# New costs in the planner that orders the attention stages of an eight-core encoder kernel

## The chip, the cores and the metric

The kernel runs on one Trainium2 chip, as one program on all 8 cores. Each core computes one batch element; no core talks to another. The metric is the device time of the slowest core, in microseconds (us); three runs of the kernel before are shown, with their median.

## What is computed

A trunk of four layers over 2048 rows of 1024 channels. Layers 0 and 1 are gated MLPs with spatial mixing. Layers 2 and 3 are stick-breaking attention with 8 heads of 128 channels, whose keys and values are computed once and shared. After each mixer an embedding, gated by the stream, is added. The part that the change touches, cut from the reference:

```python
for i in range(S // Q_BLOCK):
    z = jnp.einsum('bthd,bshd->bhts', qb, kb) * scale
    log_beta = jnp.where(causal, jax.nn.log_sigmoid(z), -jnp.inf)
    log_1m = jnp.where(causal, jax.nn.log_sigmoid(-z), 0.0)
    suffix = lax.cumsum(log_1m, axis=3, reverse=True) - log_1m
    a = jnp.exp(log_beta + suffix)
    outs.append(jnp.einsum('bhts,bshd->bthd', a, vb))
...
mix = (o * jax.nn.silu(gate)) @ b_w_out[j]
h = h + mix
h = h + jax.nn.sigmoid(h @ ple_gate_w[i]) * (p[i] @ ple_w[i])
```

## The kernel before, in words

**Before the attention.** Four phases of the gated MLP (two layers, two halves of 1024 rows each), then a short phase for keys and values. Their order is written out by hand, and the change leaves it alone. They end some 1184 us into the span.

**The attention** has eight stages, b = 0 to 7: layer 2 + b // 4, and group b % 4 of 512 query rows. The rows are reversed, so group 0 has four key blocks of 512 columns to look at, group 1 three, group 2 two and group 3 one. A head of a stage is therefore 16, 12, 8 or 4 units (`attention_units`). A unit u is 128 query rows by one key block; a block on the diagonal is narrower for the later rows, with 512, 384, 256 and 128 columns. Each unit goes through a fixed chain:

- `S` (TensorE, L919): one score product into one of four PSUM banks. It needs the bank of unit u-4 to have been scanned.
- `keep` (ScalarE, L1133): the sigmoid, in place.
- `remain` (VectorE, L1371, L1374, L1378): the running product along the keys, a scan.
- `share` (GpSimd, L1576): the difference of neighbours, which are the attention weights, to bf16.
- `turn` (SyncE, L1628 and L1632): a DMA transpose from SBUF to SBUF for two units. Where they lie on the diagonal it is two DMAs for the second pair (L1628). `AT_ALL` holds three groups of four units.
- `V` (TensorE, L939): for four units at once, four products with the values, in two pieces of two. It needs both transposes of its group to have landed. V n belongs to the units 4n to 4n+3.

After the last V of a head, `og` (VectorE, L1391) multiplies by the gate, and frees the one PSUM bank in which V sums.

Around these chains go the other products, as filler on TensorE: `q` and `g` (L957, queries and gate of a head, two pieces of four products each; ScalarE copies them at L1140, L1147 and L1148, GpSimd makes `sg` at L1589), `out` (L972, the output product of the stage before), `gate` and `pin` (L986, L999, the embedding), and for the norms `ms` (L737) and `bc` (L745). VectorE has `bh` (L1397), `bmul` (L1403), `hn` (L1204, the normed stream, eight pieces for each stage), `diag` (L1178) and `eps` (L1171). GpSimd has `hple` (L1581) and `add` (L1485). SyncE also issues the loads of weights (L1645), each of which waits (L1643) until its slot has been read. `hn` n makes the input of stage n - 12; its buffer is the one that the `gate` products of stage n - 14 read, so hn 16, for stage 4, can't start before the last `gate` of stage 2, and that runs late in stage 3.

**What sets the order.** `schedule` (from L262) is a list scheduler that runs when the kernel is built. Each operation has an engine, a cost `dur`, what it comes after, and a `rank`. An operation may start on another engine `lag` after its predecessor has ended, which is HOP (0.25) by default, FAR (0.8) for a few, LANDED (5.0) for a load, and TURNED for a transpose, whose own cost on SyncE is 1.25. At each step the planner takes the operation that can start earliest in its own clock. Between those that can start at the same time on TensorE it takes the lowest rank: S has -2000, V -1000, ms and bc -900, the second pieces of fillers about -500, and first pieces their nominal time. First pieces are held back until a set unit's S (`since`). The planner's costs leave no trace on the chip but one: **the order of the instructions on each engine**. Every engine then works its list strictly in that order and waits where the semaphores say.

```python
if pick is None or t < pick[0] - 1e-9 or (t <= pick[0] + 1e-9 and score < pick[1]):
    pick = (t, score, k)
```

The loops over `order["PE"]`, `order["ACT"]`, `order["DVE"]`, `order["POOL"]` and `order["SP"]` near the end of each engine's program write the lists out.

Of the kernel before, what the change touches and what calls it, by code (L numbers as in the profile page):

```python
# [261 lines left out]
def schedule(units):  # L262
# [19 lines left out]
        last_u[x["b"], x["hd"]] = x["u"]  # L282

    ops = {}
    HOP, FAR, TURNED, LANDED = 0.25, 0.8, 5.0, 5.0

    def op(key, engine, dur, *after, rank=0.0, lag=HOP, bank=None, frees=None, since=None):
        ops[key] = dict(engine=engine, dur=dur, after=[a for a in after if a is not None], rank=rank, lag=lag, bank=bank,
# [25 lines left out]
            nominal["lv", 0, 2 * vc + h] = late(vc, 0) - 1.0  # L314
    for hd in range(N_HEADS):
        t = nominal["lk", 0, hd]
        op(("lk", 0, hd), "PE", 1.9, ("load", "LK", 0, hd // 2), ("lk", 0, hd - 1) if hd else None, rank=t, bank="take", since=by(t))
        op(("lkc", 0, hd), "ACT", 0.6, ("lk", 0, hd), rank=0.2, frees=("lk", 0, hd))
    for vc in range(2):
        for i in range(8):  # L320
            t = late(vc, i)
            op(("lv", vc, i, 0), "PE", 0.95, ("load", "LV", 0, 2 * vc), ("load", "LV", 0, 2 * vc + 1),
               ("lv", vc, i - 1, 1) if i else ("lv", 0, 7, 1) if vc else None, rank=t + 3.0, bank="take",
               since=by(t))
            op(("lv", vc, i, 1), "PE", 0.95, ("lv", vc, i, 0), rank=t - 500.0, lag=FAR)
            op(("lvc", vc, i), "ACT", 0.6, ("lv", vc, i, 1), rank=0.2, frees=("lv", vc, i, 0))
    for x in units:
        u, b, hd, ii = x["u"], x["b"], x["hd"], x["ii"]
        op(("S", u), "PE", 0.25 * wide(x), ("remain", u - Z_RING) if u >= Z_RING else None,
           ("qcopy", b, hd) if x["first"] and ii == 0 else None,  # L330
           ("lkc", 0, hd) if b == 0 and x["j"] == 3 else None, rank=-2000.0)
        op(("keep", u), "ACT", 0.15 + 0.44 * wide(x), ("S", u), rank=-50.0)
        op(("remain", u), "DVE", scan(x), ("keep", u), ("share", u - 4) if u >= 4 else None, rank=0.8)
        m = u // 2
        op(("share", u), "POOL", 0.21 + 0.85 * wide(x), ("remain", u), ("one", b, hd) if x["diag"] else None,
           ("turn", m - AA_PAIRS) if u % 2 == 0 and m >= AA_PAIRS else None, rank=0.0)
        if u % 2 == 1:
            n = u // 4
            op(("turn", m), "SP", 1.25, ("share", u), ("V", n - AT_RING, 1) if n >= AT_RING else None, lag=TURNED)
        if ii == 3:  # L340
            n = u // 4
            for h in range(2):
                before = (b, hd - 1) if hd else (b - 1, 7)
                op(("V", n, h), "PE", 0.5 * wide(x) if x["diag"] else 0.5, ("turn", 2 * n), ("turn", 2 * n + 1),
                   ("V", n, 0) if h else None, ("lvc", hd // 4, x["j"] * 4 - 5) if b == 0 and x["j"] > 1 else None, ("og",) + before if x["first"] and before[0] >= 0 else None, rank=-1000.0)
    for b in B_PHASES:
        for hd in range(N_HEADS):
            u0, u1, m = first_u[b, hd], last_u[b, hd], b * 8 + hd
            op(("one", b, hd), "POOL", 0.1, ("share", u0 - 1) if u0 else None, rank=-1.0)
            ready = ("hn", NB0 + b, 7) if b else None  # L350
            two = (b, hd - 2) if hd > 1 else (b - 1, hd + 6)
            for k, dur in (("q", 1.0), ("g", 1.0)):
                free = ("S", last_u[two]) if k == "q" and m >= 2 else ("og", (m - 3) // 8, (m - 3) % 8) if k == "g" and m >= 3 else None
                rank = nominal[k, b, hd]
                op((k, b, hd, 0), "PE", dur, ready, ("load", "QG", b, hd), free, rank=rank, bank="take", since=by(rank))
                op((k, b, hd, 1), "PE", dur, (k, b, hd, 0), rank=rank - 500.0, lag=FAR, bank=(k, b, hd, 0))
            op(("qcopy", b, hd), "ACT", 0.6, ("q", b, hd, 1), rank=0.0, frees=("q", b, hd, 0))
            op(("gsig", b, hd), "ACT", 1.2, ("g", b, hd, 1), ("sg", (m - 1) // 8, (m - 1) % 8) if m else None,
               rank=0.3, frees=("g", b, hd, 0))
            op(("sg", b, hd), "POOL", 1.25, ("gsig", b, hd), ("og", (m - 3) // 8, (m - 3) % 8) if m >= 3 else None, rank=0.6)  # L360
            op(("og", b, hd), "DVE", 0.68, ("V", u1 // 4, 1), ("sg", b, hd), ("lv", 1, 3, 1) if m == 2 else None,
               ("out", (m - OG_RING) // 8, 7, 1) if m >= OG_RING else None, rank=0.6)
        for d in range(8):
            rank = nominal["out", b, d]
            dur = [0.25 * len(r) for r in parts_of("out", b)]
            op(("out", b, d, 0), "PE", dur[0], ("og", b, 6 if b == 7 else 7), ("load", "BO", b, d // 2), rank=rank,
               bank="take", since=by(rank) if b < 7 else None)
            op(("out", b, d, 1), "PE", dur[1], ("out", b, d, 0), ("og", b, 7), rank=rank - 500.0, lag=FAR if b < 7 else HOP)
            op(("bh", b, d), "DVE", 0.7, ("out", b, d, 1), rank=0.7, frees=("out", b, d, 0))
            op(("cast", b, d), "ACT", 0.65, ("bh", b, d), rank=0.4)  # L370
            rank = nominal["gate", b, d]
            op(("gate", b, d, 0), "PE", 1.0, ("cast", b, 7), ("load", "PL", b, d), rank=rank, bank="take",
               since=by(rank) if b < 7 else None)
            op(("gate", b, d, 1), "PE", 1.0, ("gate", b, d, 0), rank=rank - 500.0, lag=FAR if b < 7 else HOP)
# [1325 lines left out]
```

How the kernel before makes its waits and increments, by code:

```python
    def tensor_program():  # L714
# [3 lines left out]
        def take(b):  # L718
            if b in free:
                pe.wait_ge(*free.pop(b))
# [8 lines left out]
        def weights(key):  # L729
            pe.wait_ge(*at(f"ring{slot_of[key]}" if key[1] == "a" else f"bring{slot_of[key]}", key))
            return slot_ap[slot_of[key]]
# [1 line left out]
        def mean_square(n, b):  # L733
            pe.wait_ge(*added(n, 7))
            for i in range(4):
                i_ = pe.matmul(PS[b][:, i:i + 1], lhsT=sums_of(n)[0][:, i * 128:(i + 1) * 128], rhs=ONESF[:, 0:1], start=True,
                               stop=True)
                if i == 3:
                    i_.then_inc(*done("ms_acc", n))
# [1 line left out]
        def spread(n, b):  # L742
            pe.wait_ge(*at("dg_made", n))
            pe.matmul(PS[b][:, :], lhsT=ONESF, rhs=spread_of(n)[0], start=True, stop=True).then_inc(*done("bc_acc", n))
# [1 line left out]
        def norm_bit(x):  # L747
            if x[0] == "ms":
                b = next_bank("ms", x[1])
                mean_square(x[1], b)
                free[b] = at("eps_made", x[1])
            elif x[0] == "bc":
                b = next_bank("bc", x[1])
                spread(x[1], b)
                free[b] = at("rsb_made", x[1])
        pe.wait_ge(*at("cstf"))
        for p in A_PHASES:
            ht = HT4[p % 2]
            bits = norm_bits(p)
# [3 lines left out]
                    b = next_bank("v", p, c, ii)  # L764
                    if p > 0 and c == 0 and ii % 4 == 0:
                        pe.wait_ge(*at("hn_made", 2 * p + ii // 4, 7))
                    for k in range(8):
```

## Time and profile before

| | us |
|---|---|
| median of 3 runs | 2187.24 (2186.98 to 2187.72) |
| the profiled execution | 2183.27 |
| span of its slowest core (of all cores 2172.9 to 2182.2) | 2182.2 |
| VectorE busy, whole span | 1559.0 (71%) |
| TensorE busy, whole span | 1999.0 (92%) |
| GpSimd busy, whole span | 1021.4 (47%) |

Busy time is that of the instructions in the trace. Matmuls are pipelined, so a matmul's row can overlap the next one's; where instructions stand back to back, the distance of their starts is the better cost. Idle time of an engine matters only where it is that engine, or the chain through it, that the end waits for. All rows are of core 5, the slowest of the profiled execution.

### The profile page before, as it was taken

What the parts mean: (1) busy time and instruction counts of PE and PEld (TensorE: products, weight loads), DVE (VectorE), ACT (ScalarE), POOL (GpSimd) and SP (SyncE); (2) the same over time, 40 slices, a digit from 0 to 9 for tenths busy, and PEclk for the clock granted to TensorE, in tenths of its full rate; (3) what the DMA queues carried; (4) which work ended last, traced back from release to release, by engine and by line L of the source; (5) the groups of instructions that cost most, each with busy time, mean ns of one, the idle gap of its engine ahead of it and who ended that gap; (6) DMA issues with size and microseconds to landing.
All of it is one profiled execution on the core that took longest, in us unless ns stands there. A gap on an engine that the chain in (4) does not pass through costs nothing.

```text
span 2182.2 us, 36537 instructions; the slowest of 8 cores (2172.9 to 2182.2 us)
## 1 busy us (share of the span) xinstructions
PE 1999.0 (92%) x9428; PEld 897.0 (41%) x9428; DVE 1559.0 (71%) x2140; ACT 874.1 (40%) x1631; POOL 1021.4 (47%) x1200
## 2 busy tenths in 40 slices
PE   6999999999999999999999977889896877989896
PEld 2444444544444444444444432334342323334343
DVE  4777355873568735676456899999757999989666
ACT  3342033420334203432043654545444655556442
POOL 3231002310023100321002887888867899899861
PEclk9999999999999999999999998999998998989998
DMA  7689554995548945589455887888765787789774
GB/s 149 152 126 135 73 82 78 135 125 76 89 84 132 129 67 88 89 124 129 63 83 111 160 168 140 160 165 174 151 162 116 158 164 145 152 164 193 157 201 144
DMA packets 360309, 283.29 MB, mean 130 GB/s; under 512 B 306352, under 2 KB 308656, under 8 KB 358832
## 3 DMA queue, kind: packets, MB, share of 16 engines
q1 hardware_dynamic: 330112, 166.97, 35.3%
q0 software_dynamic: 30000, 113.98, 34.9%
q8 instruction: 88, 1.44, 0.3%
q14 instruction: 109, 0.89, 0.2%
HBM read 313.06 MB, written 33.55 MB: 159 GB/s over the span
## 4 chain that ended last, share of the span: by engine, by line
PE 66%; DVE 12%; issue 8%; POOL 5%; DMA 4%; ACT 3%; SPq 1%; DVEq 0%; POOLq 0%; ACTq 0%
PE ps L770 9%; PE ps L811 9%; PE ps L805 9%; PE ps L829 9%; PE ps L957 6%; PE ps L842 5%; PE ps L919 3%; PE ps L986 3%; DVE BP L1374 3%; POOL HTO L1576 3%; PE ps L972 2%; PE ps L939 2%; DVE BP L1378 2%; PE ps L863 2%; DMA AT_ALL<-MISC 2%
## 5 line engine op out<-in xcount | busy, mean ns | idle before, releaser
L1576 POOL TENSOR_TENSOR HTO<-BP 128x512 bf16<-128x512 f32 (+1 forms) x480 | 428.0, 908 | 128.3 <-DVE BP L1371 82.6
L1457 POOL DMA_DIRECT2D RING<-wts x172 | 94.2, 549 | 792.9 <-PE ps L811 209.0
L1133 ACT ACTIVATE ps<-ps 128x512 f32<-128x512 f32 (+3 forms) x640 | 319.1, 520 | 285.4 <-PE ps L919 282.6
L1374 DVE TENSOR_TENSOR_SCAN BP<-ps,BP,CST 128x512 f32<-128x512 f32 x256 | 313.4, 1266 | 24.6 <-POOL HTO L1576 18.1
L919 PE MATMUL ps<-XK,MISC 128*128 128x512 bf16 (+3 forms) x640 | 208.6, 358 | 94.6 <-DVE BP L1374 55.7
L957 PE MATMUL ps<-HTA,RING 128*128 128x512 bf16 x1024 | 266.0, 396 | 6.5 <-DVE HTA L1204 5.4
L1371 DVE TENSOR_TENSOR_SCAN BP<-ps,CST 128x512 f32<-128x512 f32 (+3 forms) x256 | 195.4, 805 | 61.3 <-ACT ps L1133 57.9
L829 PE MATMUL ps<-XK,RING 128*128 128x512 bf16 x1024 | 223.0, 379 | 3.0 <-DVE XK L1314 2.6
L939 PE MATMUL ps<-AT_ALL,GV 128*128 128x512 bf16 (+3 forms) x640 | 160.0, 366 | 31.6 <-DMA AT_ALL<-MISC 16.6
L1485 POOL TENSOR_TENSOR SQQ<-SQQ 128x512 f32<-128x512 f32 x105 | 135.3, 1289 | 95.7 <-ACT SQQ L1055 94.5
L1106 ACT ACTIVATE SI<-ps 128x512 f32<-128x512 f32 x64 | 38.2, 597 | 328.2 <-PE ps L842 326.4
L1277 DVE BATCH_NORM_STATS2 MISC<-GV 128x6 f32<-128x512 bf16 x128 | 87.9, 692 | 102.0 <-ACT GV L1082 101.9
L919 PEld LDWEIGHTS ps<-XK,MISC 128*128 128x128 bf16 x640 | 63.0, 98 | 235.9 <-issue 197.4
L1378 DVE TENSOR_TENSOR_SCAN BP<-ps,BP,CST 128x512 f32<-128x512 f32 x128 | 156.2, 1263 | 1.1 <-ACT ps L1133 1.1
L1576 POOL TENSOR_TENSOR MISC<-BP 128x512 bf16<-128x512 f32 (+2 forms) x160 | 147.7, 932 | 16.8 <-DVE BP L1374 13.6
L829 PEld LDWEIGHTS ps<-XK,RING 128*128 128x128 bf16 x1024 | 99.7, 98 | 124.5 <-issue 6.7
L957 PEld LDWEIGHTS ps<-HTA,RING 128*128 128x128 bf16 x1024 | 99.0, 101 | 125.8 <-issue 29.9
L1321 DVE SCALAR_TENSOR_TENSOR MISC<-SI,ps 128x512 bf16<-128x512 f32 x128 | 87.4, 683 | 76.9 <-ACT SI L1096 76.4
L1091 ACT ACTIVATE MISC<-ps 128x512 bf16<-128x512 f32 x128 | 76.1, 594 | 142.1 <-PE ps L805 81.8
L1337 DVE TENSOR_TENSOR H<-H,ps 128x512 f32<-128x512 f32 x64 | 44.0, 687 | 123.6 <-PE ps L829 123.6
L1055 ACT ACTIVATE SQQ<-H 128x512 f32<-128x512 f32 x144 | 90.0, 630 | 102.7 <-POOL SQQ L1485 85.5
L972 PE MATMUL ps<-HTO,RING 128*128 128x512 bf16 x512 | 125.4, 381 | 1.1 <-DVE H L1397 0.4
(126 smaller groups left out, 3257.2 us busy)
## 6 DMA issues: line engine op xcount, KB each, us to landing
RING<-wts POOLq DMA_DIRECT2D x140, 512.0 KB, 7.0
RING<-wb SPq DMA_DIRECT2D x104, 512.0 KB, 4.4
wb<-wts POOLq DMA_DIRECT2D x48, 512.0 KB, 11.0
RING<-wb SPq DMA_DIRECT2D x61, 320.0 KB, 3.8
RING<-wts POOLq DMA_DIRECT2D x32, 320.0 KB, 4.3
y<-H SPq DMA_DIRECT2D x32, 256.0 KB, 2.6
AT_ALL<-HTO SPq DMA_TRANSPOSE x288, 3.2
H<-x SPq DMA_DIRECT2D x8, 512.0 KB, 16.6
```

The source lines that it names most:

```text
L770: i_ = pe.matmul(PS[b][:, :], lhsT=(ht if p else XR4)[:, ii // 4, k, (ii % 4) * 128:(ii % 4 + 1) * 128], rhs=wv[k // 4][:, k % 4, :], star ...
L805: i_ = pe.matmul(PS[b][:, :], lhsT=w3[:, k, 0:128], rhs=ht[:, st, k, :], start=k == 0, stop=k == 7)
L811: i_ = pe.matmul(PS[b][:, :], lhsT=w3[:, k, 128:256], rhs=ht[:, st, k, :], start=k == 0, stop=k == 7)
L829: i_ = pe.matmul(PS[b][:, :], lhsT=w3[:, k, :], rhs=X3[:, k, st * 512:(st + 1) * 512], start=k == 0, stop=k == 15, skip_group_check=True)
L919: pe.matmul(PS[z][:, x["c0"]:], lhsT=QT[x["hd"] % 2][:, x["ii"] * 128:(x["ii"] + 1) * 128], rhs=KT3[:, x["hd"], x["j"] * 512 + x["c0"]:(x[ ...
L939: i_ = pe.matmul(PS[O_BANK][:, 0:ni * 128], lhsT=V3[:, x["j"] * 4 + kb, x["hd"] * 128:(x["hd"] + 1) * 128], rhs=AT4[n % AT_RING][:, 0:ni, ...
L957: i_ = pe.matmul(PS[pb][:, :], lhsT=w3[:, kk, c0:c0 + 128], rhs=HTB[:, b % 2, kk, :], start=kk == 0, stop=kk == 7, skip_group_check=True)
L1133: act.activation(out=z, in_=z, func=AF.Sigmoid, scale=-float(SCALE)).then_inc(*done("sn_made", u))
L1371: dve.tensor_tensor_scan(out=P3[:, ii, c0 + 1:513], data0=PS[u % Z_RING][:, c0:], data1=MASK[:, 0:512 - c0], initial=1.0, op0=ALU.mult, op ...
L1374: dve.tensor_tensor_scan(out=P3[:, ii, 0:512][:, ::-1], data0=PS[u % Z_RING][:, :], data1=MASK, initial=P3[:, ii, 512:513], op0=ALU.mult, ...
L1378: dve.tensor_tensor_scan(out=P3[:, ii, 1:513], data0=PS[u % Z_RING][:, :], data1=MASK, initial=P3[:, ii, 0:1], op0=ALU.mult, op1=ALU.bypass) \
L1576: pool.tensor_tensor(out=AA[u % (2 * AA_PAIRS)][:, c0:], in0=before, in1=left, op=ALU.subtract).then_inc(*done("a_made", u))
```

## The change

Only numbers in `schedule` change: TURNED from 5.0 to 6.0, TensorE's pieces to 0.225 for each 512-column product (before 0.25), the two norm products `ms` and `bc` to 1.0 and 1.1 (before 1.9 and 2.1), VectorE's `og`, `bh` and `bmul` to 0.62 (before 0.68, 0.7 and 0.68), `hn` to 0.68 (before 0.8), GpSimd's `sg` to 1.27 (before 1.25). The costs of `keep`, `remain`, `share`, of the transposes' issue, the loads' landing, and the nominal times and stage lengths (`PHASE_LENGTH`) stay. No instruction is added or taken away; on the chip only the order of instructions on the engines, and with it the slots and banks that the planner hands out, can differ.

```diff
-    HOP, FAR, TURNED, LANDED = 0.25, 0.8, 5.0, 5.0
+    HOP, FAR, TURNED, LANDED = 0.25, 0.8, 6.0, 5.0
...
-        op(("lk", 0, hd), "PE", 1.9, ...
+        op(("lk", 0, hd), "PE", 1.8, ...
-            op(("lv", vc, i, 0), "PE", 0.95, ...
+            op(("lv", vc, i, 0), "PE", 0.9, ...
-        op(("S", u), "PE", 0.25 * wide(x), ...
+        op(("S", u), "PE", 0.225 * wide(x), ...
-                op(("V", n, h), "PE", 0.5 * wide(x) if x["diag"] else 0.5, ...
+                op(("V", n, h), "PE", 0.45 * wide(x) if x["diag"] else 0.45, ...
-            for k, dur in (("q", 1.0), ("g", 1.0)):
+            for k, dur in (("q", 0.9), ("g", 0.9)):
-            op(("sg", b, hd), "POOL", 1.25, ...
-            op(("og", b, hd), "DVE", 0.68, ...
+            op(("sg", b, hd), "POOL", 1.27, ...
+            op(("og", b, hd), "DVE", 0.62, ...
-            dur = [0.25 * len(r) for r in parts_of("out", b)]
+            dur = [0.225 * len(r) for r in parts_of("out", b)]
-            op(("bh", b, d), "DVE", 0.7, ...
+            op(("bh", b, d), "DVE", 0.62, ...
-            op(("gate", b, d, 0), "PE", 1.0, ...
+            op(("gate", b, d, 0), "PE", 0.9, ...
-            op(("pin", b, d), "PE", 0.5, ...
+            op(("pin", b, d), "PE", 0.45, ...
-            op(("bmul", b, d), "DVE", 0.68, ...
+            op(("bmul", b, d), "DVE", 0.62, ...
-            op(("hn", n, k), "DVE", 0.8, ...
+            op(("hn", n, k), "DVE", 0.68, ...
-            op(("ms", n), "PE", 1.9, ...
+            op(("ms", n), "PE", 1.0, ...
-        op(("bc", n), "PE", 2.1, ...
+        op(("bc", n), "PE", 1.1, ...
```

## Rows read from the trace of the kernel before

**Rows 1.** Windows, one for each stage b = 0 to 7, and the tail.
```profile
core 5: us, PE busy (x) PEld busy (x) DVE busy (x) ACT busy (x) POOL busy (x), PEclk, DMA share, GB/s
1187.00:1343.00 156.00, 131.55 (x552) 52.29 (x550) 145.79 (x144) 90.88 (x178) 129.14 (x142) 0.93 0.76 151
1343.00:1471.00 128.00, 110.05 (x474) 44.55 (x474) 120.94 (x131) 69.07 (x135) 111.10 (x124) 0.95 0.83 161
1471.00:1571.00 100.00, 88.80 (x405) 38.69 (x403) 82.53 (x98) 53.29 (x109) 82.25 (x94) 0.95 0.86 167
1571.00:1654.00 83.00, 72.63 (x350) 33.90 (x347) 45.91 (x67) 37.80 (x81) 53.55 (x65) 0.94 0.60 146
1654.00:1816.00 162.00, 125.02 (x523) 48.29 (x523) 157.33 (x159) 92.64 (x179) 146.08 (x157) 0.95 0.73 148
1816.00:1948.00 132.00, 113.40 (x481) 46.21 (x482) 122.88 (x133) 73.67 (x144) 120.05 (x132) 0.92 0.79 159
1948.00:2056.00 108.00, 93.53 (x427) 41.05 (x425) 90.01 (x109) 59.30 (x119) 95.89 (x109) 0.94 0.85 176
2056.00:2118.00 62.00, 60.10 (x297) 28.36 (x296) 40.09 (x58) 32.16 (x69) 42.58 (x54) 1.00 0.71 190
2118.00:2182.00 64.00, 45.29 (x199) 20.94 (x197) 37.83 (x59) 20.53 (x36) 16.44 (x16) 0.85 0.52 146
```
**Rows 2.** Groups by line of the attention: TensorE's score products and value products.
```profile
L919 PE MATMUL ps<-XK,MISC 128*128 128x512 bf16 (+3 forms) x640 | 208.6, 358 | 94.6 <-DVE BP L1374 55.7 <-DVE BP L1378 19.3 <-DVE BP L1371 17.3
L939 PE MATMUL ps<-AT_ALL,GV 128*128 128x512 bf16 (+3 forms) x640 | 160.0, 366 | 31.6 <-DMA AT_ALL<-MISC 16.6 <-DMA AT_ALL<-HTO 11.9 <-DVE HTO L1391 1.0
```
**Rows 3.** One tile, AT_ALL: who waited for the transposes, and their landing.
```profile
  PE ps L939: 28.5, 15
...
DMA to landing us min/median/max: 2.3/3.2/7.9
```
**Rows 4.** Timeline of TensorE, late in stage 2 (start, duration, what, [idle before]).
```profile
1535.01 0.38 PE L919 MATMUL ps<-XK,MISC 128*128 128x512 bf16 x1
1537.16 0.70 PE L939 MATMUL ps<-AT_ALL,GV 128*128 128x512 bf16 x4 [1.77 <-DMA AT_ALL<-HTO]
...
1540.29 1.89 PE L986 MATMUL ps<-HTA,RING 128*128 128x512 bf16 x8
1542.02 0.59 PE L999 MATMUL ps<-WP,RING 128*128 128x512 bf16 x2
1543.37 1.02 PE L939 MATMUL ps<-AT_ALL,GV 128*128 128x512 bf16 x4 [0.75 <-DMA AT_ALL<-MISC]
```
**Rows 5.** Timeline of TensorE, stage 3, stage 6 and the step into stage 7.
```profile
1589.50 0.70 PE L939 MATMUL ps<-AT_ALL,GV 128*128 128x512 bf16 x4 [0.73 <-DMA AT_ALL<-MISC]
...
1980.36 1.02 PE L939 MATMUL ps<-AT_ALL,GV 128*128 128x512 bf16 x4 [1.30 <-DMA AT_ALL<-MISC]
...
2051.01 1.87 PE L939 MATMUL ps<-AT_ALL,GV 128*128 128x512 bf16 x4 [0.50 <-DMA AT_ALL<-MISC]
```
**Rows 6.** Timeline around the step from stage 3 into stage 4.
```profile
1640.02 2.40 SPq L1628 DMA_TRANSPOSE AT_ALL<-MISC  x2
1640.12 4.03 DVE L1204 SCALAR_TENSOR_TENSOR HTA<-H,VEC,ps 128x512 bf16<-128x512 f32 x6
...
1646.87 1.22 PE L939 MATMUL ps<-AT_ALL,GV 128*128 128x512 bf16 x4 [8.42 <-DMA AT_ALL<-MISC]
...
1647.89 5.33 PE L957 MATMUL ps<-HTA,RING 128*128 128x512 bf16 x16
...
1654.28 2.97 DVE L1371 TENSOR_TENSOR_SCAN BP<-ps,CST 128x512 f32<-128x512 f32 x4 [5.25 <-ACT ps L1133]
```
**Rows 7.** Windows before, in and after that step.
```profile
1632.00:1639.00 7.00, 6.45 (x31) 2.94 (x29) 4.97 (x8) 4.42 (x10) 4.32 (x5) 1.00 0.73 225
1639.00:1651.00 12.00, 4.13 (x12) 1.69 (x13) 5.84 (x9) 2.21 (x4) 8.04 (x9) 0.59 0.68 96
```
**Rows 8.** Timeline of TensorE and VectorE in the tail.
```profile
2133.97 1.02 PE L737 MATMUL ps<-CSTF,SQQ 128*128 128x1 f32 x8
2136.59 1.22 PE L939 MATMUL ps<-AT_ALL,GV 128*128 128x512 bf16 x4 [1.60 <-DMA AT_ALL<-MISC]
2137.61 4.10 PE L972 MATMUL ps<-HTO,RING 128*128 128x512 bf16 x14
...
2140.52 4.87 DVE L1397 TENSOR_TENSOR H<-H,ps 128x512 f32<-128x512 f32 x8 [1.17 <-PE ps L972]
```
**Rows 9.** Waits of SyncE's queue in the attention: us in total, times, longest.
```profile
SPq L1643 <- PE ps L957: 48.0, 17, 10.2
...
SPq L1643 <- PE ps L972: 14.6, 7, 8.9
SPq L1643 <- PE ps L999: 12.9, 14, 2.9
```

More of the change, by code:

```diff
@@ L316, in schedule @@
         t = nominal["lk", 0, hd]
-        op(("lk", 0, hd), "PE", 1.9, ("load", "LK", 0, hd // 2), ("lk", 0, hd - 1) if hd else None, rank=t, bank="take", since=by(t))
+        op(("lk", 0, hd), "PE", 1.8, ("load", "LK", 0, hd // 2), ("lk", 0, hd - 1) if hd else None, rank=t, bank="take", since=by(t))
         op(("lkc", 0, hd), "ACT", 0.6, ("lk", 0, hd), rank=0.2, frees=("lk", 0, hd))
@@ L321, in schedule @@
             t = late(vc, i)
-            op(("lv", vc, i, 0), "PE", 0.95, ("load", "LV", 0, 2 * vc), ("load", "LV", 0, 2 * vc + 1),
+            op(("lv", vc, i, 0), "PE", 0.9, ("load", "LV", 0, 2 * vc), ("load", "LV", 0, 2 * vc + 1),
                ("lv", vc, i - 1, 1) if i else ("lv", 0, 7, 1) if vc else None, rank=t + 3.0, bank="take",
                since=by(t))
-            op(("lv", vc, i, 1), "PE", 0.95, ("lv", vc, i, 0), rank=t - 500.0, lag=FAR)
+            op(("lv", vc, i, 1), "PE", 0.9, ("lv", vc, i, 0), rank=t - 500.0, lag=FAR)
             op(("lvc", vc, i), "ACT", 0.6, ("lv", vc, i, 1), rank=0.2, frees=("lv", vc, i, 0))
@@ L328, in schedule @@
         u, b, hd, ii = x["u"], x["b"], x["hd"], x["ii"]
-        op(("S", u), "PE", 0.25 * wide(x), ("remain", u - Z_RING) if u >= Z_RING else None,
+        op(("S", u), "PE", 0.225 * wide(x), ("remain", u - Z_RING) if u >= Z_RING else None,
            ("qcopy", b, hd) if x["first"] and ii == 0 else None,
@@ L343, in schedule @@
                 before = (b, hd - 1) if hd else (b - 1, 7)
-                op(("V", n, h), "PE", 0.5 * wide(x) if x["diag"] else 0.5, ("turn", 2 * n), ("turn", 2 * n + 1),
+                op(("V", n, h), "PE", 0.45 * wide(x) if x["diag"] else 0.45, ("turn", 2 * n), ("turn", 2 * n + 1),
                    ("V", n, 0) if h else None, ("lvc", hd // 4, x["j"] * 4 - 5) if b == 0 and x["j"] > 1 else None, ("og",) + before if x["first"] and before[0] >= 0 else None, rank=-1000.0)
@@ L359, in schedule @@
                rank=0.3, frees=("g", b, hd, 0))
-            op(("sg", b, hd), "POOL", 1.25, ("gsig", b, hd), ("og", (m - 3) // 8, (m - 3) % 8) if m >= 3 else None, rank=0.6)
-            op(("og", b, hd), "DVE", 0.68, ("V", u1 // 4, 1), ("sg", b, hd), ("lv", 1, 3, 1) if m == 2 else None,
+            op(("sg", b, hd), "POOL", 1.27, ("gsig", b, hd), ("og", (m - 3) // 8, (m - 3) % 8) if m >= 3 else None, rank=0.6)
+            op(("og", b, hd), "DVE", 0.62, ("V", u1 // 4, 1), ("sg", b, hd), ("lv", 1, 3, 1) if m == 2 else None,
                ("out", (m - OG_RING) // 8, 7, 1) if m >= OG_RING else None, rank=0.6)
@@ L368, in schedule @@
             op(("out", b, d, 1), "PE", dur[1], ("out", b, d, 0), ("og", b, 7), rank=rank - 500.0, lag=FAR if b < 7 else HOP)
-            op(("bh", b, d), "DVE", 0.7, ("out", b, d, 1), rank=0.7, frees=("out", b, d, 0))
+            op(("bh", b, d), "DVE", 0.62, ("out", b, d, 1), rank=0.7, frees=("out", b, d, 0))
             op(("cast", b, d), "ACT", 0.65, ("bh", b, d), rank=0.4)
             rank = nominal["gate", b, d]
-            op(("gate", b, d, 0), "PE", 1.0, ("cast", b, 7), ("load", "PL", b, d), rank=rank, bank="take",
+            op(("gate", b, d, 0), "PE", 0.9, ("cast", b, 7), ("load", "PL", b, d), rank=rank, bank="take",
                since=by(rank) if b < 7 else None)
-            op(("gate", b, d, 1), "PE", 1.0, ("gate", b, d, 0), rank=rank - 500.0, lag=FAR if b < 7 else HOP)
+            op(("gate", b, d, 1), "PE", 0.9, ("gate", b, d, 0), rank=rank - 500.0, lag=FAR if b < 7 else HOP)
             m = b * 8 + d - 2
@@ L377, in schedule @@
             op(("esig", b, d), "ACT", 0.6, ("gate", b, d, 1), last, rank=0.3, frees=("gate", b, d, 0))
-            op(("pin", b, d), "PE", 0.5, ("gate", b, d, 1), ("embed", b), rank=rank - 400.0, bank="take",
+            op(("pin", b, d), "PE", 0.45, ("gate", b, d, 1), ("embed", b), rank=rank - 400.0, bank="take",
                lag=FAR if b < 7 else HOP)
-            op(("bmul", b, d), "DVE", 0.68, ("esig", b, d), ("pin", b, d), rank=0.6, frees=("pin", b, d))
+            op(("bmul", b, d), "DVE", 0.62, ("esig", b, d), ("pin", b, d), rank=0.6, frees=("pin", b, d))
             op(("hple", b, d), "POOL" if b < 7 else "DVE", 1.31 if b < 7 else 0.7, ("bmul", b, d), rank=0.6)
@@ L397, in schedule @@
                     op(("add", n, k), "POOL" if n < NF0 + 3 else "DVE", 1.31 if n < NF0 + 3 else 0.75, ("sq", n, k), rank=0.9)
-            op(("hn", n, k), "DVE", 0.8, ("bc", n), clear, unread, ("hn", n, k - 1) if k else None,
+            op(("hn", n, k), "DVE", 0.68, ("bc", n), clear, unread, ("hn", n, k - 1) if k else None,
                ("bh", 7, 7) if n == NF0 + 2 else None, rank=0.9,
@@ L405, in schedule @@
         else:
-            op(("ms", n), "PE", 1.9, ("add", n, 7), rank=-900.0, bank="take")
+            op(("ms", n), "PE", 1.0, ("add", n, 7), rank=-900.0, bank="take")
             op(("eps", n), "DVE", 0.16, ("ms", n), ("diag", o) if o else None, rank=0.2, frees=("ms", n))
@@ L409, in schedule @@
             op(("diag", n), "DVE", 1.26, ("pow", n), rank=0.2)
-        op(("bc", n), "PE", 2.1, ("diag", n), clear, unread, rank=-900.0, bank="take")
+        op(("bc", n), "PE", 1.1, ("diag", n), clear, unread, rank=-900.0, bank="take")
     chains = [[("S", u) for u in range(n_u)], [("keep", u) for u in range(n_u)], [("remain", u) for u in range(n_u)],
```

## The prediction

> **What bounds the kernel now.** I read the stages first, by windows [rows 1]. The attention takes some 995 of the 2182.2 us of the span; what comes before it keeps its order, so all of the effect must lie in those nine windows. Two kinds of stage stand out. In stages 0, 1, 4 and 5 VectorE is busy for 145.79 of 156, 120.94 of 128, 157.33 of 162 and 122.88 of 132 us: its scans set the pace, and it idles for only 10 + 7 + 5 + 9 = 31 us. In stages 2, 3, 6 and 7 (100, 83, 108 and 62 us) it idles for 17, 37, 18 and 22 us, and TensorE, with all its filler, sets the pace.
>
> Then I read the groups by line for what TensorE waits for [rows 2]. The score products wait 94.6 us for scans. Most of that lies in the stages where VectorE sets the pace, and costs nothing. The value products (V) wait 31.6 us, of which 28.5 us, in 15 waits, for a transpose to land [rows 3]. Such a wait costs time where TensorE sets the pace and another product stands ready behind it. The timelines [rows 4 to 6, 8] tell which of the 15 are of that sort.
>
> **What the planner gets wrong.** It plans a piece of four products as 1.0 us. In the trace eight products start at 1540.29 and their successor at 1542.02, 1.73 for two pieces, or 0.865 each [rows 4]. The new cost of 0.9 is nearer, and leaves 4% for slow stretches of the clock (granted 0.92 to 0.95 in most stages [rows 1]). On VectorE six pieces of hn take 4.03 us, 0.67 each [rows 6] (planned 0.8, now 0.68), and eight of bh 4.87 us, 0.61 each [rows 8] (0.7, now 0.62). The norm product ms starts its eight small matmuls at 2133.97 and lasts 1.02 [rows 8] (1.9, now 1.0). So TensorE runs ahead of its plan and comes to V before the transpose has landed. Both the shorter pieces and TURNED push V behind more filler.
>
> **Part by part.**
>
> Step A, the step from stage 3 into stage 4. Rows 6 show it whole. The last hn of stage 4's input ends at 1640.12 + 4.03 = 1644.15, and q of stage 4 could start. But V 79 stands ahead of it in TensorE's list and waits 8.42 us for its transpose, until 1646.87; q starts at 1647.89, and VectorE's first scan of stage 4 at 1654.28, after 5.25 us of idling. The planner put V 79 first by a hair. From the start of bc 16, its rules give q ready after 2.1 + 0.25 + 8 x 0.8 + 0.68 (one bmul between) + 0.25 = 9.68. The last share of V 79's units ends, in its clock for the kernel before, 2.95 after that start, which gives V ready after 2.95 + 0.25 + 1.25 + 5.0 = 9.45. (These are sums over the planner's list, no times of the chip.) With the new numbers q is ready after 1.1 + 0.25 + 8 x 0.68 + 0.62 + 0.25 = 7.66 and V after 10.45: the order turns round, with 2.8 to spare. Then q starts at about 1644.4, 3.5 us earlier than 1647.89, and all behind it moves, as stage 4 is one where VectorE sets the pace. I take 3.5; the ends are 0 (if something else then comes last) and 5.25, VectorE's whole idle time there.
>
> The clock: in 1639 to 1651 TensorE was granted 0.59, against 1.00 just before, after it had run dry at 1638.5 [rows 6, 7]. Sixteen products at 1647.89 took 5.33 us where eight take 1.73 at full clock [rows 4, 6]. The new order still runs dry there for some 6 us, so q will be slow again; I count nothing for the clock.
>
> Step B, V waits inside stages where TensorE sets the pace, with filler behind: 1.77 and 0.75 us in stage 2 [rows 4], 0.73 in stage 3, 1.30 in stage 6 and 0.50 at the step into stage 7 [rows 5], 5.05 in sum. TensorE's shorter costs and the longer lag let a filler piece of 0.865 or more go ahead. The ends are 0 and 5.05; I take 4.5, since V 67 (the 0.75) came so late that one piece may not cover it. Two large waits stay: 4.8 us ahead of stage 3 and 4.0 ahead of stage 7. They are part of the 28.5 us [rows 3], but there TensorE has nothing else, and the hn pieces end after V.
>
> Step C, the tail. After ms at 2133.97, V 159 waits 1.60 us, and the seven products of the last out column but one come behind it, in the row of 14 [rows 8]. The planner now sees V 159 ready 1.0 later and the six columns before it shorter by 6 x 0.175, so that column (1.58) fits ahead. It fills the wait; V starts perhaps 0.3 later, and og behind it takes its own time. I take 1.0, between 0 and 1.6.
>
> Step D, what is given back. SyncE's queue is worked in order, and a load that waits for its slot holds back the transposes behind it: 48.0 + 14.6 + 12.9 = 75.5 us in 38 waits now [rows 9]. The planner will believe that slots come free 10% sooner and place loads further ahead. No row shows what that adds to a transpose that matters. The lower end is a gain of 1 (other places get better), the upper end 38 waits of 0.25, or 9.5. I take 1.0, since V now leaves a microsecond more room.
>
> The costs of og, bmul and sg, and of the early keys and values (lk, lv), I put at 0: they shift places by hundredths in stages with filler or idle time behind them; without that cover one misplaced piece costs 0.62 to 0.87. No instruction or DMA is added.
>
> The sum is 3.5 + 4.5 + 1.0 - 1.0 = 8.0 us. The profiled execution took 2183.27, 1.1 over its span and 4.0 below the median of 2187.24. Against the median the forecast is **2179.2 us**, 0.37% less.
>
> **A rule against the change.** The transposes land 3.2 us after their issue in the median, 2.3 at best, 7.9 at worst [rows 3]. The planner counts 5.0 after the 1.25 of the issue, and now 6.0, so it already plans V later than the typical transpose needs.
>
> The Trainium skill, "DMA: Bandwidth & Descriptors", section "Anatomy of one DMA", gives about 2.0 us of fixed cost plus the bytes over 436 GB/s, measured on the GpSimd-issued path. By that, as an estimate, a 256 KB transpose lands in 2.6 us and TURNED should have gone down, not up. The trace agrees for the fastest ones, at 2.3, and not for those that V waited for. That is the first rival.
>
> **Rivals.** 1. *V planned too late.* In stages 3 and 7 a head is a single group of four units, 16 heads in all. If each V goes behind one more filler piece, og and the g product that reuses its buffers three heads on come later by 0.865 each, at most 16 x 0.865 = 13.8 us. With step A kept it gives 2187.2 + 13.8 - 3.5 = 2197.5; for half of the heads 2190.6. It decides against the change from 5 heads on (3.5 / 0.865), if the others of my steps fail. For it: VectorE idles for 22 and 37 us in these stages [rows 1]. Against: TensorE has 60.10 of 62 us busy in stage 7, so a V put later only changes places with other work. Chance 0.13.
>
> 2. *SyncE's queue.* Step D at its upper end, 9.5, with A gone because the transposes of the next heads are late: 2187.2 + 9.5 - 5.5 (B and C) = 2191.2, and somewhat more if loads and transposes collide. Chance 0.07.
>
> 3. *The waits only move.* The planner's list is greedy, so each earlier choice shifts all later ones. For every V that gets its room another may lose it, and the gap ahead of stage 4 may fill with another wait. Then between 0 and 4 us are left: 2185. For it: 31 us is all that VectorE idles in four of the stages, and the big gaps are chains, not bad places. Chance 0.26.
>
> 4. *More than that.* The truer costs also help the scans start sooner in stages 0, 1, 4 and 5. A third of VectorE's 31 us of idling there, about 10, on top of 8: 2169. Chance 0.09.
>
> **How the numbers follow.** The forecast case, 8 us with its parts between 4.4 and 14, has 0.45. About 0.2% (4.4 us) is what a measurement of this kernel can tell from no change. Faster by more than that are the forecast and rival 4, and a sliver of rival 3: 0.55. Within it: most of rival 3 and the milder half-heads case of rival 1: 0.27. Slower: the rest of rivals 1 and 2, 0.18. The range goes from rival 4's 2169 to 2195, which takes in rival 2 and rival 1 for some 12 heads.
>
> **What would show it.** In the profile after: the first scan of stage 4 stands close to 1650 instead of 1654.28, counted from an equal start, with four L957 pieces before L939, not behind it. V's waits for transposes fall from 28.5 to some 20 us. In the tail one L972 column stands ahead of the last L939. The four stages that VectorE paces keep their lengths within 2 us each. Wrong would be: SyncE's waits for slots well above 75.5 us with V waits that grow; longer stages 3 and 7 with og late; or V waits that fall while the stage lengths stay.

## The result, and the profile after

The ratio of the kernel after to the one before is **0.9971**, 95% interval 0.9958 to 0.9985: 0.29% faster, about 6.3 us of 2187.9. Forecast was 0.37%, 8 us. Of ten executions of each kernel, four of the kernel after were over 7% slower, with a lower granted clock on the four cores of one die; they are left out, as are such executions in every ratio below.

Windows of the kernel after, core 4, its slowest (2177.3 us), one for each stage and one pair for the last. They answer to [rows 1]:

```profile
1190.00:1344.00 154.00, 131.10 (x554) 53.45 (x552) 147.96 (x145) 91.55 (x179) 130.57 (x143) 0.93 0.77 153
1344.00:1471.00 127.00, 108.47 (x470) 44.82 (x470) 120.40 (x129) 67.47 (x133) 108.87 (x123) 0.96 0.80 159
1471.00:1569.00 98.00, 87.43 (x411) 39.93 (x410) 82.60 (x98) 54.28 (x111) 82.59 (x95) 0.95 0.84 173
1569.00:1648.00 79.00, 71.92 (x347) 33.58 (x345) 45.84 (x67) 38.08 (x83) 53.47 (x65) 0.96 0.63 155
1648.00:1822.00 174.00, 133.21 (x537) 52.90 (x538) 160.79 (x163) 93.35 (x180) 151.36 (x161) 0.89 0.69 141
1822.00:1950.00 128.00, 110.44 (x472) 45.59 (x473) 120.47 (x129) 72.12 (x142) 115.94 (x128) 0.95 0.78 157
1950.00:2055.00 105.00, 91.25 (x426) 41.30 (x425) 89.06 (x110) 58.88 (x118) 96.45 (x108) 0.93 0.81 183
2055.00:2113.00 58.00, 57.64 (x288) 27.48 (x286) 40.18 (x59) 30.92 (x67) 40.98 (x52) 1.00 0.77 196
2113.00:2178.00 65.00, 45.15 (x205) 20.43 (x203) 37.35 (x59) 21.23 (x37) 17.61 (x18) 0.89 0.51 149
```

The eye should stop at the fifth row. Stage 4 takes 174 us where it took 162 between rounded cuts, with much the same VectorE work (160.79 us busy, before 157.33) and a lower clock on TensorE (0.89, before 0.95).

To compare kernels without rounding I take the start of each stage's first scan (the 1st, 129th, 225th, 289th and so on of the 640 scans), the start of the last scan, and the end, on each of the 8 cores of one profiled execution, and the median of each difference:

```
stage            0      1      2      3      4      5      6      7    tail   sum of medians
before        156.3  126.0   97.8   81.7  165.9  130.1  107.9   67.5   57.2   990.4
after         153.1  127.4   96.7   79.1  174.1  127.5  104.7   64.4   58.1   985.1
difference     -3.2   +1.4   -1.1   -2.6   +8.2   -2.6   -3.2   -3.1   +0.9    -5.3
```

So a net 5 us is what is left of 15.8 us won in six stages and 10.5 lost in two and the tail. The forecast had neither of the two large numbers. Each row comes from one execution. Between executions of the kernel before that count for the ratios, the median of the eight cores' spans scatters by some 1.5 us (standard deviation over 19 of them), so a difference of 1 us in the sum says little.

The step from stage 3 into stage 4 in the timeline of the kernel after, which answers to [rows 6]:

```profile
1635.97 4.03 DVE L1204 SCALAR_TENSOR_TENSOR HTA<-H,VEC,ps 128x512 bf16<-128x512 f32 x6
...
1640.25 5.90 PE L957 MATMUL ps<-HTA,RING 128*128 128x512 bf16 x16 [5.95 <-DVE HTA L1204]
...
1645.98 0.71 PE L919 MATMUL ps<-XK,MISC 128*128 128x512 bf16 x4
...
1646.53 0.71 PE L939 MATMUL ps<-AT_ALL,GV 128*128 128x512 bf16 x4
1647.48 0.69 DVE L1391 TENSOR_TENSOR HTO<-ps,MISC 128x512 bf16<-128x512 f32 x1 [7.48 <-PE ps L939]
...
1648.09 2.96 DVE L1371 TENSOR_TENSOR_SCAN BP<-ps,CST 128x512 f32<-128x512 f32 x4
```

q follows the last hn within 0.25 us, g comes right behind q, and V 79 (L939) stands behind them and behind the first four scores. From the end of the last hn to the first scan it is 8.1 us here, where core 5 of before had 10.1. Over the eight cores the medians are 7.8 and 9.1.

TensorE's waits for transposes, in the kernel after (us in total, times, longest), against 28.5 in 15 [rows 3]; and SyncE's waits for slots, against 75.5 in 38 [rows 9]:

```profile
PE ps L939 <- DMA AT_ALL<-HTO: 7.3, 2, 6.9
PE ps L939 <- DMA AT_ALL<-MISC: 6.3, 3, 3.8
```

```profile
SPq L1643 <- PE ps L957: 49.8, 29, 7.9
SPq L1643 <- PE ps L999: 30.1, 24, 2.6
...
SPq L1643 <- PE ps L972: 18.0, 11, 7.7
...
SPq L1643 <- PE ps L902: 1.7, 1, 1.7
SPq L1643 <- PE ps L888: 1.7, 1, 1.7
```

Both moved as the prediction's steps B and D have it: V's waits to 13.6 us in 5, the slots' to 101.3 in 66. These are two single cores. Over all eight, V's waits go from 22.3 to 28.5 us before (median 26.2) to 12.1 to 15.0 after (12.9). The experiments ask whether either is what the time followed. Where they give V's waits, it is for the slowest core of the profiled execution.

### The profile page after: what moved, and what is told of

Read it like the earlier page. It is cut to its first block, busy times and chain, and to the rows that moved or that the text cites. A ratio compares the mean times of both kernels' runs of the same rounds, so it can differ in the third digit from the quotient of the medians.

```text
span 2177.3 us, 36537 instructions; the slowest of 8 cores (2168.4 to 2177.3 us)
## 1 busy us (share of the span) xinstructions
PE 1995.3 (92%) x9428; PEld 902.2 (41%) x9428; DVE 1559.5 (72%) x2140; ACT 872.4 (40%) x1631; POOL 1021.9 (47%) x1200
## 4 chain that ended last, share of the span: by engine, by line
PE 69%; DVE 12%; issue 8%; POOL 5%; DMA 3%; ACT 2%; DVEq 0%; SPq 0%; POOLq 0%; ACTq 0%
PE ps L770 9%; PE ps L805 9%; PE ps L811 9%; PE ps L829 9%; PE ps L957 8%; PE ps L842 5%; PE ps L972 3%; PE ps L986 3%; PE ps L919 3%; DVE BP L1374 3%; POOL HTO L1576 3%; PE ps L939 3%; DVE BP L1378 2%; PE ps L863 1%; DVE BP L1371 1%
## 5 line engine op out<-in xcount | busy, mean ns | idle before, releaser
L1374 DVE TENSOR_TENSOR_SCAN BP<-ps,BP,CST 128x512 f32<-128x512 f32 x256 | 313.0, 1265 | 29.2 <-POOL HTO L1576 22.1
L939 PE MATMUL ps<-AT_ALL,GV 128*128 128x512 bf16 (+3 forms) x640 | 157.4, 362 | 17.6 <-DMA AT_ALL<-HTO 7.3
```

Of the source, the lines that this page charges most:

```text
L939: i_ = pe.matmul(PS[O_BANK][:, 0:ni * 128], lhsT=V3[:, x["j"] * 4 + kb, x["hd"] * 128:(x["hd"] + 1) * 128], rhs=AT4[n % AT_RING][:, 0:ni, ...
L1374: dve.tensor_tensor_scan(out=P3[:, ii, 0:512][:, ::-1], data0=PS[u % Z_RING][:, :], data1=MASK, initial=P3[:, ii, 512:513], op0=ALU.mult, ...
```

## The experiments

All are whole kernels. The stage lengths below are medians over 8 cores of one profiled execution, worked out as above; the ratios are to the kernel before, run on the same chip.

**TURNED alone.**

```diff
-    HOP, FAR, TURNED, LANDED = 0.25, 0.8, 5.0, 5.0
+    HOP, FAR, TURNED, LANDED = 0.25, 0.8, 6.0, 5.0
```

> Of the change only TURNED is 6.0; all other costs are those of before. Theory 1, that of the prediction (the room for V is what pays, and the longer lag gives it): V's waits for transposes fall from 28.5 us to below 20, q of stage 4 goes ahead of V 79, stage 4 begins about 2 us nearer to the end of stage 3, and the time falls by 3 us or more, to 2184.5 or less against 2187.5. Theory 2 (the truer costs pay, and the longer lag only makes the planner hold back shares on GpSimd whose buffer it believes still in flight, which lengthens the stages that VectorE paces): V's waits fall as well, but stage 4 grows by some 6 to 9 us as it did with the whole change (from 165.3 to 174.4 between first scans), and the time does not fall: between no change and 8 us slower.

Measured 1.0042 (1.0029 to 1.0056): slower by 9 us. V's waits fell, to 20.4 us in 11. Its waits in the view of waits, and that of og behind it:

```profile
DVE HTO L1391 <- PE ps L939: 41.8, 19, 8.3
PE ps L939 <- DMA AT_ALL<-HTO: 10.6, 4, 5.0
PE ps L939 <- DMA AT_ALL<-MISC: 9.8, 7, 3.2
```

og now waits 41.8 us for V, where it waited 26.2 before, so part of the wait may have gone on to the next engine. But it waits 33.2 us in the kernel after, which is faster, so this wait does not tell the loss either. Stage 4 took 172.8, stage 2 99.3, the tail 59.2. Theory 1 is refuted for TURNED alone.

**All costs without TURNED.** The diff shown ahead of the prediction, less its first line.

> All of the change but TURNED, which stays at 5.0. Theory 1: V still comes too early, its waits stay near 28 us, and of the 4 to 6 us of the whole change less than half is left: 2185 or more against 2187.5. Theory 2: the stages that TensorE paces shorten as with the whole change (2, 3, 6 and 7 by 2 to 4 us each), stage 4 does not grow (at most 168 us between first scans), and the time falls further than with the whole change: by 8 to 14 us, to 2174 to 2180.

Measured 0.9964 (0.9950 to 0.9978), no worse than the whole change; the two intervals overlap, so that it is better isn't shown. V's waits are 18.9 us in 9. Stage 4 still takes 171.0, so theory 2 is right about who brings the gain and wrong about stage 4.

**TensorE's pieces alone**, and **the norm products, VectorE's pieces and sg alone**, the two halves of the costs. First the pieces:

```diff
-        op(("S", u), "PE", 0.25 * wide(x), ...
+        op(("S", u), "PE", 0.225 * wide(x), ...
...
-        op(("gate", b, d, 0), "PE", 1.0, ...
+        op(("gate", b, d, 0), "PE", 0.9, ...
```

> Only TensorE's pieces (0.225 for a 512-column product) are changed; ms, bc, VectorE's and GpSimd's costs and TURNED are those of before. Theory 1: as with all costs but TURNED, V's waits near 28 us and a gain of 2 us at most. Theory 2: the pieces carry most of the gain in stages 2, 3, 6 and 7; 4 to 10 us faster, stage 4 at most 169 us. If neither, VectorE's costs or the norm products matter more than either theory has it, and the time stays within 2 us.

Measured 0.9993 (0.9976 to 1.0009): stages 2, 3, 6 and 7 are 2.6 to 3.3 us shorter, as with the whole, but stage 1 (129.7) and the tail (61.5) give it back. Then the other half:

```diff
-            op(("hn", n, k), "DVE", 0.8, ...
+            op(("hn", n, k), "DVE", 0.68, ...
...
-        op(("bc", n), "PE", 2.1, ...
+        op(("bc", n), "PE", 1.1, ...
```

> The other half of the cost changes: ms, bc, VectorE's pieces and sg as in the change, TensorE's pieces and TURNED as before. TensorE's pieces alone gave 0.9993 with a longer tail (+4.3 us) and a longer stage 1 (+3.7); all costs without TURNED gave 0.9964 with neither. If the parts simply add, this one gives the difference, about 0.997 (6 us faster), with a tail and a stage 1 that are shorter than before by 4 and 2 us. If it is the whole set that fits together, the tail is at most 1 us shorter than before and the time within 3 us of it.

Measured 0.9987 (0.9975 to 0.9998), the tail 54.6 against 57.2. The halves multiply to 0.998 where all the costs have 0.9964; with intervals of 0.0011 to 0.0017 to each side, that doesn't show that the times fail to add. The stages don't add: stage 1 grows by 3.7 and 1.2 us with the halves and by 1.5 with both, the tail by 4.3 and -2.6 with the halves and by 0.1 with both.

**V 79 moved by hand**, step A alone, in the order of the kernel before:

```diff
     order, bank_of, slot_b, before_b = schedule(units)
+    pe_list = order["PE"]
+    for h in range(2):
+        pe_list.remove(("V", 79, h))
+    at_q = pe_list.index(("q", 4, 0, 1)) + 1
+    pe_list[at_q:at_q] = [("V", 79, 0), ("V", 79, 1)]
```

> The kernel before, with its costs, and one thing moved by hand in TensorE's list: the two pieces of V 79 go behind q of stage 4. This is step A of the prediction alone. Theory 1 and the prediction: q starts 3.5 us earlier and the time falls by 3.5 us, to 2184. Rival: VectorE has og behind V 79 ahead of the first scan of stage 4 in its list, so it takes V's place as the last wait, and of the 3.5 us between 1 and 2 are left (with the whole change the first scan came 8.1 us after the last hn, before it was 10.1).

The time of the slowest core is unclear, 1.0031 (0.9978 to 1.0083). The profile is not: every stage is within 0.6 us of before, but stage 3 takes 79.6 against 81.7, and hn to scan 7.2 against 9.1. So the swap is worth 2 us in the step. The spans on record agree: the median of the eight cores, taken over the executions that count, is 2174.9 us against 2178.4 before. Timelines of TensorE and VectorE on core 1, with the lines shifted by the edit (L962 is q and g, L944 V, L924 the scores, L1209 hn, L1396 og, L1376 the scan):

```profile
1641.96 3.57 PE L962 MATMUL ps<-HTA,RING 128*128 128x512 bf16 x8 [5.95 <-DVE HTA L1209]
1645.33 0.79 PE L944 MATMUL ps<-AT_ALL,GV 128*128 128x512 bf16 x4
1645.95 1.89 PE L962 MATMUL ps<-HTA,RING 128*128 128x512 bf16 x8
1647.67 0.71 PE L924 MATMUL ps<-XK,MISC 128*128 128x512 bf16 x4
```

```profile
1637.67 4.04 DVE L1209 SCALAR_TENSOR_TENSOR HTA<-H,VEC,ps 128x512 bf16<-128x512 f32 x6
1646.35 0.69 DVE L1396 TENSOR_TENSOR HTO<-ps,MISC 128x512 bf16<-128x512 f32 x1 [4.65 <-PE ps L944]
1648.90 2.97 DVE L1376 TENSOR_TENSOR_SCAN BP<-ps,CST 128x512 f32<-128x512 f32 x4 [1.85 <-ACT ps L1138]
```

The scan waits for ScalarE, thus for the scores, not for og: og is done 1.85 us earlier. The scores stand behind V and both pieces of g; behind g they stood before as well. Over the eight cores of the profile of before, q starts 1.9 to 3.7 us after the last hn, 2.2 in the median, and the 3.7 is core 5's; with V moved it starts 0.25 after on every core. From q to the first score it is 5.3 us before and 5.7 now, with V in between.

**og moved as well**, behind the first four scans of stage 4:

```diff
+    dve_list = order["DVE"]
+    dve_list.remove(("og", 3, 7))
+    at_scan = dve_list.index(("remain", 323)) + 1
+    dve_list[at_scan:at_scan] = [("og", 3, 7)]
```

> The kernel before, V 79 moved by hand behind q of stage 4 as in the swap alone (stage 3 went from 81.7 to 79.6), and og of the last head of stage 3 moved behind the first four scans of stage 4 in VectorE's list. If og was what kept the rest of step A's 3.5 us, the first scan comes another 1 to 1.5 us sooner, stage 3 at 78.1 to 78.6, and the time 3 to 4 us under before. If not (ScalarE's or TensorE's part of the chain ends last), stage 3 stays at 79.6.

Stage 3 took 79.7, hn to scan 7.1, so og was not in the way, as the rows above already say. The time was 0.9988 (0.9977 to 0.9999), 2.6 us faster than before; the median of the cores' spans is 2174.6 against 2177.3. Against the swap alone that is no visible difference.

**The two uses of the lag apart.** TURNED holds back V, and also any share on GpSimd that would overwrite a buffer still being transposed. In the kernel before, for V alone:

```diff
-                    r = max(r, end[a] + (ops[a]["lag"] if ops[a]["engine"] != ops[f]["engine"] else 0.0))
+                    lag = (5.0 if f[0] == "share" else 6.0) if a[0] == "turn" else ops[a]["lag"]
+                    r = max(r, end[a] + (lag if ops[a]["engine"] != ops[f]["engine"] else 0.0))
```

> The costs of before, and the lag of 6.0 only where V comes after a transpose; a share on GpSimd that waits for the transpose of its buffer keeps 5.0. TURNED alone made the kernel 0.42% slower, in stage 4 (+6.9 us), the tail (+2.0), stage 2 (+1.5) and stages 1 and 5 (+1.5 each). Theory 2 (the held shares cost it): most of that goes; stage 4 within 2 us of before (165.9), the time within 2 us of before. Rival, theory 3 (V planned later is what costs, through og and the buffers behind it): stage 4 stays at 172 or more and the kernel 6 us or more slower.

Measured 0.9997 (0.9987 to 1.0008). V's waits are down to 8.8 us in 4 on core 7, and to 12.1 in the median of the cores (26.2 before, 12.9 with the whole change), and the time is that of before. For the shares alone (6.0 and 5.0 exchanged):

> The converse: costs of before, V keeps 5.0, only the shares are planned with 6.0. Theory 2: the loss of TURNED alone comes back, stage 4 at 170 to 174, 5 to 9 us slower. Theory 3: stage 4 within 2 us of before, the time within 2 us.

Measured 1.0003 (0.9992 to 1.0013), stage 4 at 169.7. Neither use alone moves the time beyond its interval, and both together cost 0.42%: neither theory 2 nor theory 3 explains it. With the other costs of the change and 6.0 for V alone:

> The whole change, but with 5.0 for the shares. Theory 2 and the prediction's step B together: no worse than all costs without TURNED (0.9964 of before), stage 4 at 171 or less, and V's waits at or below 13.5 us; 2176 or less against 2185. Theory 3: stage 4 at 174 as with the whole change, 0.9971 or more.

Measured 0.9980 (0.9967 to 0.9993), V's waits 13.7 us in 6, stage 4 at 173.7. So stage 4 grows without the longer lag for shares too.

**TURNED at 4.0**, with the other costs of the change.

> All costs of the change, and TURNED at 4.0, nearer to the 3.2 us in which a transpose lands in the median. If a lag near the typical landing is best, as the rule quoted in the prediction has it, the time is below that of TURNED 5.0 (0.9964). If V then meets transposes that haven't landed, its waits go from 18.9 to 28 us or more, and the stages that TensorE paces (2, 3, 6, 7) grow by 1 us or more each: 0.998 or more.

Measured 0.9980 (0.9969 to 0.9992). V's waits are 18.3 + 15.1 = 33.4 us in 22. Stage 4 is at 164.4, the shortest of all, and stages 0, 3 and 5 at 157.2, 81.0 and 134.0 give it back. So the shorter lag, the prediction's first rival, shows no gain, and V meets more transposes that haven't landed. The Trainium skill, "DMA: Bandwidth & Descriptors", section "Anatomy of one DMA", fits a DMA issued by GpSimd with about 2.0 us plus its bytes over 436 GB/s. The trace does not agree for these transposes, which SyncE issues. Their landing in the kernel before, first those of 256 KB (L1632), then the two DMAs for a pair on the diagonal, by the kernel's slices 64 and 32 KB (L1628), each with V's waits for them:

```profile
  PE ps L939: 6.4, 8
...
DMA to landing us min/median/max: 3.0/3.6/7.9
```

```profile
  PE ps L939: 22.1, 7
...
DMA to landing us min/median/max: 2.3/2.4/7.0
```

So the 2.3 us that the prediction set beside its estimate of 2.6 us for 256 KB belongs to the small ones, and no 256 KB transpose landed in less than 3.0. And most of V's waits, 22.1 of 28.5 us, were for the pairs on the diagonal. There the planner counts 1.25 us on SyncE for what are two DMAs, and the chip took 2.40 for both [rows 6]. The change leaves that cost as it was, and no run tests it.

**Scores issued twice**, with all costs but TURNED, in stage 4 alone; the second product overwrites the first with the same values:

```diff
+            for _ in range(x["b"] in (4,)):
+                pe.matmul(PS[z][:, x["c0"]:], lhsT=QT[x["hd"] % 2][:, x["ii"] * 128:(x["ii"] + 1) * 128],
+                          rhs=KT3[:, x["hd"], x["j"] * 512 + x["c0"]:(x["j"] + 1) * 512], start=True, stop=True)
             pe.matmul(PS[z][:, x["c0"]:], lhsT=QT[x["hd"] % 2][:, x["ii"] * 128:(x["ii"] + 1) * 128],
```

> All costs of the change without TURNED, and in stage 4 alone each score product is issued twice into its bank (128 products more on TensorE, some 24 us at full clock; the output is the same). It asks whether stage 4 grew (from 165.9 to 171.0) because TensorE, which idles there, was granted half its clock for 31 to 34 us in place of 18 to 31. Theory 4 (the clock): the low stretches fall below 20 us and stage 4 shrinks to 168 or less. Rival (the order itself, which puts filler ahead of scores and shares behind other work): the clock may rise, but stage 4 stays at 171 or grows by the added work.

Measured 0.9998 (0.9987 to 1.0009); stage 4 took 179.2, 8.2 more than with the costs alone. The granted clock in it was 0.91 to 0.94 over the cores, against 0.90 to 0.91. And in stages 0, 1, 4 and 5:

> The same in stages 0, 1, 4 and 5, the ones that VectorE paces. Theory 4: each of them 1 to 3 us shorter than with the costs alone (154.0, 127.5, 171.0, 127.9), the time at 0.994 or less of before, under both kernels. Rival: no stage shorter, the time at 0.9964 or more.

Measured 1.0081 (1.0061 to 1.0101). Windows of stage 0, first the costs alone (core 7), then with doubled scores (core 4):

```profile
1189.00:1343.10 154.10, 129.36 (x554) 52.97 (x551) 147.82 (x144) 91.46 (x179) 130.59 (x142) 0.96 0.79 153
```

```profile
1189.90:1353.20 163.30, 145.46 (x668) 63.93 (x680) 148.25 (x144) 91.44 (x179) 130.10 (x142) 0.99 0.72 144
```

The clock did rise, from 0.96 to 0.99 on these cores and over all eight from between 0.92 and 0.97 to 0.98 or more, and the stage still grew by 9 us. Idle time of TensorE in a stage that VectorE paces is not free to fill with work that stands ahead of a score.

## Why stage 4 grew

VectorE's waits in stage 4, before (core 5) and after (core 4):

```profile
DVE BP L1374 <- POOL HTO L1576: 2.7, 3, 1.4
DVE BP L1374 <- ACT ps L1133: 1.1, 2, 0.7
```

```profile
DVE BP L1374 <- POOL HTO L1576: 6.0, 8, 1.1
DVE BP L1374 <- ACT ps L1133: 4.4, 3, 2.8
```

VectorE's scans wait more both for shares and, through ScalarE, for scores. The 2.8 us wait stands where two gate pieces went ahead of a score while TensorE was granted 0.50 of its clock (1731.5 to 1737.1). The timeline of TensorE there, after:

```profile
1731.56 1.86 PE L986 MATMUL ps<-HTA,RING 128*128 128x512 bf16 x4
...
1735.03 1.91 PE L986 MATMUL ps<-HTA,RING 128*128 128x512 bf16 x4
...
1736.74 0.54 PE L919 MATMUL ps<-XK,MISC 128*128 128x512 bf16 x1
```

A piece of four products, 0.865 us at full clock, takes about 1.7 here. How the length goes with the clock can be read where cores of one execution, with the same order, were granted different clocks. Windows of stage 4 with TensorE's pieces alone, cores 0 and 1:

```profile
1644.70:1816.10 171.40, 130.81 (x526) 52.71 (x537) 162.20 (x162) 93.37 (x182) 150.58 (x161) 0.90 0.73 144
```

```profile
1648.00:1816.40 168.40, 129.53 (x537) 52.22 (x537) 161.75 (x163) 93.36 (x182) 150.38 (x161) 0.92 0.75 146
```

That is 3.0 us for 0.02 of the clock. In the kernel before, core 4 has 165.5 at 0.95 and core 0 168.0 at 0.91, which is 2.5 for 0.04. Over the cores of before stage 4 was granted 0.91 to 0.95, and 0.89 to 0.90 after, so the clock may go with some 3 us of the 8.2 by the second pair, or with all by the first. The order has a share of its own, as cores at one granted clock show. Stage 4 in the kernel before, core 2, and with the costs and V's lag, core 5:

```profile
1645.80:1812.00 166.20, 130.31 (x531) 50.98 (x532) 160.41 (x161) 94.14 (x183) 149.55 (x161) 0.92 0.72 149
```

```profile
1643.70:1815.00 171.30, 130.25 (x539) 52.35 (x540) 160.98 (x164) 93.25 (x181) 151.93 (x162) 0.92 0.73 143
```

That is 5 us between two orders at 0.92. How the 8.2 us of the kernel after divide is not shown. Nor is it shown that the clock is a cause, and not another sign of longer idling: the doubled scores, which were to show it, added more work than they could give back. Which change of place costs the order's share stays open. Every kernel with changed numbers has a longer stage 4 than before, by 2.3 to 8.2 us, but the one with TURNED 4.0.

## Why the prediction was right, and where its steps were not

The time and its sign fell where they were forecast, with 6.3 us against 8. The sum did not come about by its terms: that 15.8 us won and 10.5 lost came out near it is in good part luck.

- *What bounds the kernel*: this held. Nothing ahead of the attention moved by more than 1 us, and the stages that TensorE paces are each 1.1 to 3.2 us shorter, 10.0 in sum. But the stages that VectorE paces moved as much or more.
- *Step A* (3.5 us): the mechanism was right, to the instruction. The term was too large: moved alone, V 79 is worth 2.1 us in stage 3. The wait was read on core 5, where q started 3.7 us after the last hn, the latest of all cores; in the median it was 2.2, and 0.25 with V moved, which leaves 1.9. In the kernel after, q is as early, but the first scan comes 2.1 us after the first score, where it came 1.2 after before, so that 1.3 of it are left (hn to scan 7.8 against 9.1).
- *Step B* (4.5 us): the step that failed. V's waits for transposes fell from 28.5 to 13.6 us, more than forecast. But V's lag alone took them to 8.8 us (median of the cores 12.1) at a ratio of 0.9997, so shorter waits at V are not by themselves time won. Where the time went instead is not shown in general; with TURNED alone og waits longer (26.2 to 41.8 us) and stage 4 grows by 6.9. The gain comes from the costs, not from the lag: 0.9964 without it, 1.0042 with it alone.
- *Step C* (1.0 us): the out column did go ahead of V 159, whose wait fell from 1.60 to 0.53 us; the tail is 0.9 us longer all the same. The 1.60 was core 5's: on four of the eight cores of before V 159 started as soon as ms let it, 10.45 us after the last scan (median 11.1). With the column ahead it starts 13.5 after, and what follows it is some 0.9 shorter, so the term was a small loss. The half of the costs that leaves the column behind V 159 (norms and VectorE) has the shortest tail, 54.6.
- *Step D* (-1.0 us): slots are waited for longer, 101.3 us against 75.5, as foreseen; no run isolates what that costs. Rival 2, which had them cost 9.5 us and step A, did not come: step A was won in part and the time fell.
- *Costs put at 0*, and the stages that VectorE paces "within 2 us each": wrong three times over, with -3.2 in stage 0, +8.2 in stage 4 and -2.6 in stage 5. In stage 0 the 5.16 us for which VectorE waited at 1226.86 for ScalarE on core 5 of before is gone. Rivals 3 and 4 touch this: rival 3 had it that a greedy list shifts everything behind each choice, and rival 4 that stages such as 0 and 5 would gain. Neither had a stage that loses 8 us.
- *Rival 1*, V planned too late, held in a sense for TURNED alone, which lost 0.42%, but not by its mechanism: stages 3 and 7, where it had its place, took 81.5 and 68.0 against 81.7 and 67.5.

## What to carry to other kernels

When a list scheduler's costs change, the named waits tell little of the time: half of the waits went and the lag that took most of them was worth nothing. Price a change of order by stages, and count on each stage to move by several microseconds either way. Read a wait on all cores before it becomes a term: the two waits of steps A and C that were read on the slowest core were shorter on most of the others. The median over cores of a stage's length showed a 2 us step that the time of the slowest core left unclear. Test each constant alone and together. Two pairs did not add here: V's lag (0.9997) and the shares' (1.0003) make 1.0042 together, and TURNED (1.0042) and the other costs (0.9964) make 0.9971.

## What was not expected of the hardware

The cores of one execution, with the same instructions in the same order, fell into two classes: with TensorE's pieces alone, stage 4 took 168.4 us at a granted clock of 0.92 on six cores and 171.4 us at 0.90 on two. And doubling the scores in four stages raised the clock in stage 0 to 0.99 and cost 9 us there all the same.
